# A new issue order on all engines of an eight-core encoder layer, with the constants ahead of the first weight casts and an early table load

**Trace summary.** The page is one execution under the profiler, slowest core; times in us unless marked ns, Lnnn a source line. Parts: engine busy times, 40 slices in busy tenths (PEclk is TensorE's granted clock), DMA queues, the critical chain, the costliest instruction groups (busy, mean ns, idle before and its releaser), DMA issues.

```text
span 2069.6 us, 34804 instructions; the slowest of 8 cores (2063.0 to 2069.6 us)
## 1 busy us (share of the span) xinstructions
PE 2035.1 (98%) x10690; PEld 1010.0 (49%) x10690; DVE 1177.4 (57%) x1814; ACT 915.7 (44%) x1551; POOL 372.2 (18%) x782
## 2 busy tenths in 40 slices
PE   7999999999999999999999999999999999999998
PEld 3444444444444444444454455445565555455554
DVE  4888476625675166742576258634773687345243
ACT  4678557214761256512473147413751584133111
POOL 3323333102221032001210032002200321121000
PEclk9999999999999999999999999999999999999999
DMA  8868779998569883775754486447666747685662
GB/s 184 180 128 183 183 146 200 192 220 261 173 143 217 233 264 119 206 191 188 232 183 153 153 256 210 159 150 225 221 225 197 259 151 223 197 269 187 202 200 97
DMA packets 113910, 401.56 MB, mean 194 GB/s; under 512 B 14265, under 2 KB 14273, under 8 KB 113730
## 3 DMA queue, kind: packets, MB, share of 16 engines
...
## 4 chain that ended last, share of the span: by engine, by line
PE 88%; DMA 3%; DVE 3%; ACT 3%; issue 2%; POOL 1%; DVEq 0%; ACTq 0%; POOLq 0%; SPq 0%
PE ps L500 31%; PE ps L607 29%; PE ps L625 13%; PE ps L585 5%; PE ps L555 4%; DVE xcf L1278 1%; PE ps L460 1%; PE ps L543 1%; DMA wring<-wall 1%; DMA wsc<-wring 1%; DMA x<-xp 1%; PE ps L571 1%; PE ps L650 1%; PE ps L676 1%; DMA ffT<-wst 0%
## 5 line engine op out<-in xcount | busy, mean ns | idle before, releaser
L500 PE MATMUL ps<-xnT,wring 128*128 128x512 bf16 (+2 forms) x2880 | 594.7, 358 | 0.1
L607 PE MATMUL ps<-xnT,wring 128*128 128x512 bf16 (+1 forms) x2816 | 564.7, 359 | 0.9 <-DMA wring<-wall 0.8
L500 PEld LDWEIGHTS ps<-xnT,wring 128*128 128x128 bf16 x2880 | 279.1, 98 | 272.7 <-issue 2.5
L607 PEld LDWEIGHTS ps<-xnT,wring 128*128 128x128 bf16 x2816 | 274.1, 98 | 271.8 <-issue 2.1
L1014 ACT ACTIVATE sgt<-ps 128x512 f32<-128x512 f32 (+2 forms) x198 | 109.6, 554 | 462.8 <-PE ps L607 428.9
L625 PE MATMUL ps<-wring,ffT 128*128 128x512 bf16 x1276 | 279.6, 379 | 0.0
L1413 DVE SCALAR_TENSOR_TENSOR sgt<-sgt,ps 128x512 f32<-128x512 f32 (+2 forms) x198 | 125.1, 632 | 232.1 <-ACT sgt L1014 231.9
L625 PEld LDWEIGHTS ps<-wring,ffT 128*128 128x128 bf16 x1276 | 124.6, 98 | 149.0
L1278 DVE SCALAR_TENSOR_TENSOR xcf<-xa,vecs_sb,xcf 128x512 f32<-128x512 f32 (+2 forms) x240 | 161.7, 674 | 26.8 <-DVE xcf L1278 1.1
L1416 DVE SCALAR_TENSOR_TENSOR ffT<-sgt,ps 128x512 bf16<-128x512 f32 (+2 forms) x198 | 125.9, 636 | 46.0 <-PE ps L607 29.0
L1026 ACT ACTIVATE sgt<-ps 128x512 f32<-128x512 f32 x64 | 37.6, 595 | 191.0 <-PE ps L625 174.0
...
## 6 DMA issues: line engine op xcount, KB each, us to landing
...
```

Of the source, the lines that this page charges most:

```text
L500: ins = e.matmul(ps[:, b, 0:nt], lhsT=wv[:, k, c % 2 * 128:c % 2 * 128 + 128], rhs=rhs(k)[:, 0:nt], start=(k == 0), stop=(k == NCH - 1))
L607: ins = e.matmul(ps[:, b, 0:nt], lhsT=wv[:, k, j % 2 * 128:j % 2 * 128 + 128], rhs=hn_buf(t)[:, k, 0:nt], start=(k == 0), stop=(k == NCH - 1))
```

**Old kernel.**

- time before, median of 3 runs: 2073.29 us (2070.39 to 2073.39)
- the profiled execution's own time: 2071.14 us
- its span, slowest core (core 6): 2069.6 us
- spans of the eight cores: 2063.0 to 2069.6 us
- mean granted TensorE clock of the cores: 0.995 to 0.997
- TensorE matmul busy: 2035.1 us (98% of the span)
- VectorE busy: 1177.4 us (57%)
- ScalarE busy: 915.7 us (44%)
- GpSimd busy: 372.2 us (18%)
- DMA: 401.56 MB, mean 194 GB/s
- chain that ended last: TensorE 88%, DMA 3%, VectorE 3%, ScalarE 3%, issue 2%, GpSimd 1%

**Task.**

```python
def layer(x, ...):
    xn = rmsnorm(x, g_pre_mix)
    xa, ga, u, v, gates = split(xn @ w_in)            # 1024 -> 6 x 1024
    xc, conv_new = causal_conv(xa, conv_prev, conv_w, conv_b)     # width 4
    hseq, h_last = rglru(xc, h0, w_a, b_a, w_x, b_x, lam)  # gates, sqrt(1-a^2), scan
    o_a = (hseq * gelu(ga)) @ w_br_a
    vn = layernorm(gelu(v), ln_g, ln_b)
    o_b = (gelu(u) * spatial_gate(vn, w_s, b_s)) @ w_br_b   # chunks of 128, 8 groups
    g_a, g_b = split(sigmoid(gates))
    mix = (g_a * o_a + g_b * o_b) @ w_out
    x = x + rmsnorm(mix, g_post_mix)
    hn = rmsnorm(x, g_pre_ffn)
    gate, up = split(hn @ w_ffn_in)                   # 1024 -> 2 x 2816
    f = (silu(gate) * up) @ w_ffn_out
    return x + rmsnorm(f, g_post_ffn), h_last, conv_new, vn
```

**Change tried.** The step lists of all five engines are written in another order, over the whole kernel, and the PSUM banks are assigned to match. The steps are the same, with one wait more: the square of the feed-forward output (`fsq`) waits for the root of the tile before. At the start GpSimd makes the constants (`consts`, `zero`) before the first casts, and issues two casts, not five, ahead of the first root; ScalarE's `table()`, a small activation that makes it load the square-root table, stands ahead of the first squares; VectorE scales both of its x parts before it evicts the first transpose; TensorE begins with one conv and one gate product before the v products. Cut to the first lines of each list, one later line of TensorE, and the new wait:

```diff
-banks("xt", RUNS, "012306004561220710331657510263105")
+banks("xt", RUNS, "012372031315664301415432002604011")
...
 TensorE
-            warm(13, 0); warm(6, 1); xtr(0, 0); warm(5, 2); xtr(0, 1); xtr(0, 2); xtr(0, 3); v(0, 0, (0,)); v(0, 1, (0,)); ga(0, 0); v(0, 2, (0,)); ga(0, 1)
-            xa_(0, 0); u(0, 0); xa_(0, 1); v(0, 3, (0,)); v(0, 0, (1,)); u(0, 1); v(0, 1, (1,)); v(0, 2, (1,)); xtr(1, 0); v(0, 3, (1,)); xtr(1, 1); v(1, 0)
+            warm(13, 0); xtr(0, 0); warm(6, 1); xtr(0, 1); warm(5, 2); xtr(0, 2); xtr(0, 3); xa_(0, 0); ga(0, 0); v(0, 0, (0,)); v(0, 1, (0,)); v(0, 2, (0,))
+            xa_(0, 1); ga(0, 1); v(0, 3, (0,)); u(0, 0); v(0, 0, (1,)); v(0, 1, (1,)); v(0, 2, (1,)); xtr(1, 0); v(0, 3, (1,)); u(0, 1); xtr(1, 1); v(1, 0)
...
-                bb(t, 4); ma(t, 4); xa_(t + 1, 1); xa_(t + 1, 2); ma(t, 5); xa_(t + 1, 3); mb(t, 4); bb(t, 5); mb(t, 5); ma(t, 6); gate(t + 1, 0); ba(t, 4)
+                ba(t, 3); ma(t, 4); mb(t, 4); xa_(t + 1, 2); ma(t, 5); xa_(t + 1, 3); ma(t, 6); bb(t, 4); mb(t, 5); gate(t + 1, 0); ba(t, 4); mb(t, 6)
...
 ScalarE, fsq
+                if t > 0:
+                    q.wait_ge(s_rf, R(t - 1 if s < TILES[t - 1].ns else t - 2, s))
...
 ScalarE
-            xl(0, 1); vecs_load(); xl(0, 3); xsq(0, 0); xsq(0, 1); xsc(0, 1); xsq(0, 2); xsq(0, 3); table(); xsc(0, 3); xte_half(); decay(); gae(0, 0)
+            xl(0, 1); vecs_load(); xl(0, 3); table(); xsq(0, 0); xsq(0, 1); xsq(0, 2); xsc(0, 1); xsq(0, 3); xsc(0, 3); xte_half(); xae(0, 0); ve(0, 0, 0)
...
 VectorE
-            xsv(0, 0); xte(0, 0); xte(0, 1); xsv(0, 2); xte(0, 2); xte(0, 3); zero_gates(); vb(0, 0, 0); cv(0, 0); ones_row(); vb(0, 1, 0); vb(0, 2, 0)
+            xsv(0, 0); xsv(0, 2)
+            for j in range(0, 4):
+                xte(0, j)
+            vb(0, 0, 0); cv(0, 0); cv(0, 1); vb(0, 1, 0); zero_gates(); vb(0, 2, 0); vb(0, 3, 0); vb(0, 0, 1); vb(0, 1, 1); ln(0, 0); ones_row(); ln(0, 1)
...
 GpSimd
-            init(0); hin(0, 0); casts(5); hin(0, 1); casts(1); consts(); zero()
-            for j in range(0, 4):
-                rx(0, j)
-            casts(1); rx(1, 0); rx(1, 1); rv(0, 0); rv(0, 1); rx(1, 2); hsv(0, 0); rv(0, 2); casts(2); hsv(0, 1); rx(1, 3); casts(1); rv(0, 3); hin(1, 0)
+            init(0); hin(0, 0); consts(); zero(); casts(2); rx(0, 0); casts(4); rx(0, 1); rx(0, 2); rx(0, 3); hin(0, 1); casts(1); rx(1, 0); rx(1, 1)
+            casts(1); rv(0, 0); rx(1, 2); rv(0, 1); hsv(0, 0); rx(1, 3); rv(0, 2); xcg(0, 0); rv(0, 3); casts(2); xcg(0, 1); casts(1); rv(1, 0); rv(1, 1)
...
 SyncE
-            xl(0, 0); xl(0, 2); xl(1, 0); xl(1, 1); back("ga", 0); back("u", 0); xl(1, 2); xl(1, 3); gates_in(); spat_in(); back("mb", 0); back("ga", 1)
+            xl(0, 0); xl(0, 2); back("ga", 0); xl(1, 0); xl(1, 1); back("u", 0); xl(1, 2); xl(1, 3); gates_in(); spat_in(); spat_samp(); rows_load()
```

More of the change, by code:

```diff
@@ L158 @@
[L158 to L163, removed]
@@ L167 @@
+banks("ba", CHUNKS, "250264107726743772005762305521045132406423023671210676213107134035166575")
+banks("v", VHALF, "701745204576276714754370646736427207747452652324742301204545401076")
+banks("out", [(t, s, n) for t, s in RUNS for n in range(2)], "014501676701456723674523450123456723016767230123452301672367452367")
+banks("ht", RUNS, "051671055710231141551576571416741")
 banks("fg", [(t, j) for t in range(NT) for j in range(NFF)],
-      "7424602464655045574574043404446754757575757473216256535015252525253013734307430705350160046020705275"
@@ L172 @@
[L172 to L175, removed]
+      "6251705165361362460551424274646157026262626261425613521560436236230265525514463463656565027442447115"
+      "31313535356632060037715715712021730512535034127506504411531426163162517205006363717173523523253253")
@@ L176 @@
+banks("fo", [(t, n, s) for t in range(NT) for n in range(2) for s in range(TILES[t].ns)][:-1], "42376501134502761045237621037645276103456345273150246723041076545")
+banks("wsum", [(h,) for h in range(3)], "530")
+banks("add", [(i,) for i in range(3)], "530")
 banks("warm", [(i,) for i in range(3)], "777")
@@ L713, in tensor_program @@
[L713 to L718, removed]
@@ L725, in tensor_program @@
+            sp(2, 5); u(2, 5); u(2, 6); sp(2, 6); sp(2, 7); u(2, 7)
+            for j in range(14, 19):
                 fin(0, j)
[L726 removed]
+            fo(0, 0); fo(0, 1); fin(0, 19); fo(0, 2); fo(0, 3); fin(0, 20); fin(0, 21)
+            for j in range(4, 12):
                 fo(0, j)
[L728 to L729 removed]
@@ L739, in tensor_program @@
+            sp(3, 3); fin(1, 3); sp(3, 4); fin(1, 4); u(3, 5); fin(1, 5); fin(1, 6); sp(3, 5); u(3, 6); sp(3, 6); sp(3, 7); fin(1, 7); fin(1, 8); u(3, 7)
+            for j in range(9, 13):
+                fin(1, j)
+            fo(1, 0); fo(1, 1)
+            for j in range(13, 17):
+                fin(1, j)
+            fo(1, 2)
+            for j in range(17, 21):
+                fin(1, j)
+            fo(1, 3); fin(1, 21)
             for j in range(4, 12):
                 fo(1, j)
-            mb(3, 0); ma(3, 0); ba(3, 0); xtr(4, 0); bb(3, 0); mb(3, 1); ma(3, 1); mb(3, 2); xtr(4, 1); bb(3, 1); out(2, 0); out(2, 1); xtr(4, 2); out(2, 2)
@@ L751, in tensor_program @@
-            fo(2, 3); fin(2, 21)
-            for j in range(4, 12):
+            mb(3, 0); ba(3, 0); bb(3, 0); xtr(4, 0); ma(3, 0); ma(3, 1); mb(3, 1); xtr(4, 1); mb(3, 2); bb(3, 1); xtr(4, 2); out(2, 0); out(2, 1); out(2, 2)
+            xtr(4, 3); out(2, 3); ba(3, 1); mb(3, 3); ma(3, 2); bb(3, 2); xa_(4, 0); bb(3, 3); ba(3, 2); ma(3, 3); xa_(4, 1); mb(3, 4); xa_(4, 2); ba(3, 3)
+            mb(3, 5); bb(3, 4); gate(4, 0); xa_(4, 3); ma(3, 4); ba(3, 4); xa_(4, 4); gate(4, 1); hnt(2, 0); xa_(4, 5); bb(3, 5); ma(3, 5); xa_(4, 6)
@@ L771, in tensor_program @@
-                for j in range(11, 19):
+                bb(t, 7); ga(t + 1, 1); ga(t + 1, 2); gate(t + 1, 4); u(t + 1, 0); ga(t + 1, 3); ga(t + 1, 4); gate(t + 1, 5); u(t + 1, 1); fin(t - 1, 0)
+                ga(t + 1, 5); ga(t + 1, 6); gate(t + 1, 6); ga(t + 1, 7); fin(t - 1, 1); u(t + 1, 2); gate(t + 1, 7); fin(t - 1, 2); fin(t - 1, 3)
+                u(t + 1, 3); sp(t + 1, 0); u(t + 1, 4); sp(t + 1, 1); fin(t - 1, 4); sp(t + 1, 2); sp(t + 1, 3); fin(t - 1, 5); fin(t - 1, 6); u(t + 1, 5)
@@ L772, in tensor_program @@
+                u(t + 1, 6); u(t + 1, 7); fin(t - 1, 7); fin(t - 1, 8); fin(t - 1, 9); sp(t + 1, 4); sp(t + 1, 5); sp(t + 1, 6); fin(t - 1, 10)
+                fin(t - 1, 11); fin(t - 1, 12); sp(t + 1, 7)
+                for j in range(13, 18):
                     fin(t - 1, j)
-                fo(t - 1, 0); fin(t - 1, 19); fin(t - 1, 20); fin(t - 1, 21)
-                for j in range(1, 12):
+                fo(t - 1, 0); fo(t - 1, 1); fin(t - 1, 18); fin(t - 1, 19); fo(t - 1, 2); fo(t - 1, 3); fin(t - 1, 20); fin(t - 1, 21)
@@ new lines, in tensor_program @@
+            for j in range(8, 17):
+                fin(6, j)
+            u(8, 2); u(8, 3); fin(6, 17); fin(6, 18); fin(6, 19); sp(8, 0); fin(6, 20); u(8, 4); sp(8, 1); u(8, 5); sp(8, 2); sp(8, 3); fin(6, 21); u(8, 6)
+            fo(6, 0); sp(8, 4); u(8, 7); fo(6, 1); sp(8, 5); fo(6, 2); fo(6, 3); mb(8, 0); fo(6, 4); fo(6, 5); fo(6, 6); sp(8, 6); fo(6, 7); fo(6, 8)
+            sp(8, 7); ma(8, 0); fo(6, 9); fo(6, 10); fo(6, 11); ba(8, 0); bb(8, 0); mb(8, 1); out(7, 0); out(7, 1); bb(8, 1); ma(8, 1); mb(8, 2); ba(8, 1)
@@ new lines, in tensor_program @@
+            out(7, 2); bb(8, 2); ma(8, 2); ma(8, 3); mb(8, 3); ba(8, 2); mb(8, 4); bb(8, 3); ma(8, 4); hnt(7, 0); bb(8, 4); hnt(7, 1); ma(8, 5); bb(8, 5)
+            bb(8, 6); ba(8, 3); mb(8, 5); ba(8, 4); mb(8, 6); ba(8, 5); bb(8, 7); ma(8, 6); hnt(7, 2); ma(8, 7); ba(8, 6); mb(8, 7); ba(8, 7); fin(7, 0)
+            out(8, 0); out(8, 1); out(8, 2); fin(7, 1); out(8, 3); fin(7, 2); fin(7, 3); hnt(8, 0); hnt(8, 1)
+            for j in range(4, 9):
+                fin(7, j)
+            hnt(8, 2)
@@ L1070, in scalar_program @@
+            ve(2, 2, 1); ve(2, 3, 0); gae(2, 7); ve(2, 3, 1); sqrts(20, 4)
+            for j in range(3, 11):
                 fia(0, j)
-            ue(2, 2); fia(0, 10); ue(2, 3); fia(0, 11); fia(0, 12)
-            for j in range(4, 8):
-                ue(2, j)
-            for j in range(13, 22):
+            ue(2, 2); ue(2, 3); fia(0, 11); ue(2, 4); fia(0, 12); ue(2, 5); fia(0, 13); ue(2, 6); fia(0, 14); ue(2, 7)
+            for j in range(15, 22):
                 fia(0, j)
-            for j in range(0, 4):
-                ev0(0, j)
@@ L1102, in scalar_program @@
-            gae(4, 7); fia(2, 3); ue(4, 2)
-            for j in range(4, 9):
+            fa(1, 0); xsq(4, 0); fa(1, 1); xsq(4, 1); xsc(4, 0); sig(3, 'b', 0); xsc(4, 1); sig(3, 'a', 0); fa(1, 2); xsq(4, 2); fa(1, 3); xsc(4, 2)
+            sig(3, 'b', 1); sig(3, 'a', 1); xsq(4, 3); sig(3, 'b', 2); pna(2, 0); xsc(4, 3); hna(2, 0); pna(2, 1); hna(2, 1); hnb(2, 0); pna(2, 2)
```

(113 more changed lines are left out.)

465 lines of the change are left out of this document (184 added, 281 removed).

**Estimate beforehand.** TensorE was taken to bound the kernel, busy 2035.1 of 2069.6 us. The terms -5 + 1.5 - 4 + 1.5 = -6 us led from 2073.3 to about 2067 us, range 2057 to 2079 us.

**Outcome.** Run time went down by 0.73%.

The kernel after takes 2056.44 us in the median, the kernel before 2071.84 us on the same chip: a ratio of 0.9927, with a 95% interval of 0.9907 to 0.9946, or 15 us less (11 to 19 us). One more run of the kernel after took 2457 us with the clock of one die at 0.82 to 0.83, and such slow runs enter no ratio and no median here. The profiled execution took 2056.44 us; the spans of its cores are 2048.3 to 2054.6 us, against 2063.0 to 2069.6 us.

What follows compares the result with a forecast made beforehand.

Steps and rivals of the forecast that it cites:

- The start: Up to the first products: constants first and only two casts before the first root; minus 5 us, 1.5 us given back.
- an earlier x: At the start: third x part some 5 us sooner, first product near 18 us instead of 22.93 us; minus 5 us.
- later weights: Products after the first need four more pieces, issued later on full DMA engines; 1.5 us given back.
- The step from x to the first product: At the start: the third x part some 5 us sooner was to bring the first product near 18 us.
- The middle: 150 to 600 us: more distance between vector results and their products removes perhaps 4 us of idling; new gaps elsewhere cost 1.5.
- The clock: Whole kernel: reordering can return at most TensorE's 34.5 us of gaps and cannot shorten the products; no gain counted.
- The case for a loss: First 60 us: 5 us more weight stalls; middle: 7 us new waits, nothing won; about 2081 us; slower given 0.17.

**Why the prediction fell short.**

The direction was right, the size was not: I forecast 6 us less, and the change gave 15 us (11 to 19).

**The main cause.** TensorE waits less for the results of the other engines, in most stretches of the kernel. On core 3, the one followed here, it idles 9.9 us less, and the other 4.5 of 14.4 us less are busy time, the same matmuls at a higher clock. Of the 14.4 us, 11.2 us are won before tile 0's last output product ends, and the next product starts at 456 in place of 467 us. The kernel after up to there with the order of before behind it took 0.9953 of the time before (0.9936 to 0.9970); the opposite mixture took 0.9987 (0.9977 to 0.9997). Two parts of one order each bring their own gain.

**The start, net 3.5 us off: about right in size, not in its steps.** I gave 5 us for an earlier x and took 1.5 back for later weights. GpSimd's and ScalarE's early start alone brought 2.5 us (0.9988, 0.9977 to 0.9998); taking it out of the kernel after cost about 1 us by the times and 3.8 us by the spans. The step from x to the first product was wrong: on core 6 the third part of x came 4.8 us sooner, as foreseen, but the first product came at 20.4 us and not at 18, because four casts (2.63 us of issue) stand on GpSimd between the first root and the second. Nor was it the third part of x that the casts in front held up: with six of them put back into the kernel after it still landed at 11.2 us there, and the fourth came late, at 17.2 us (one trace each). And the whole start gained more than this term: on core 3 the work of the first 85 us is done about 6 us sooner. With GpSimd's and ScalarE's start put back about 2 us of it stay (median of six cores): they come with the first steps of the other lists, for which I had no term.

**The middle, net 2.5 us off: the step that failed.** I took the gaps of two windows, 150 to 300 and 300 to 600 us, 9.0 us in all, supposed that less than half of them would close, and added 1.5 us for new ones. On that same core 6 they fell by 6.2 us, to 2.9 us, and no new one over 0.5 us opened. With the clock, the middle was worth about 6 us where I had 2.5: on core 3 the kernel after is about 6.5 us ahead at 150 us and 12 us at 600 us, by the matmuls done. And I left out what lay outside these windows: 1.5 us of idle time between 60 and 150 us and 1.4 us between 1500 and 1900 us on core 3.

**The clock: a term that I put at nothing.** I wrote that an order can return no more than the gaps and cannot shorten the products themselves. It shortened them, by 4.5 us on core 3. A gap costs more than its length where the clock falls with it: behind the 4.12 us wait eight matmuls took 3.23 us at a granted clock of 0.56 and not 1.89 us, 1.3 us more; behind the shorter wait there in the kernel after, 1.94 us, they took 1.89 us.

**The case for a loss** (5 us of stalls on weights, 7 us of new waits, nothing won) adds up to 2085 us, and not to the 2081 us that I wrote. On core 3 the one stall on weights that came took 1.0 us.

**No engine got faster.** VectorE is busy 1175.9 us in place of 1177.4 us. What changed is the distance: over the 56 gates of tiles 2 to 8 (matmuls on a convolution's result, which ScalarE converts to bf16 for them), the time from the end of ScalarE's conversion to the gate's first weight load, taken from both traces, is 4.8 us in the median after and 2.6 us before (medians of the cores). At the gate that waits longest this is seen directly: the convolution ahead of it loses 2.5 us in both kernels, and TensorE waits 4.12 us before and 1.94 us after. That the greater distance is what absorbs the delays everywhere is argued from this; what is shown is only that the order closes the gaps, part by part.

**What a gap is made of.** The largest one behind the start, 4.12 us, comes for more than half from a convolution step of VectorE that took 3.06 us for 0.54 us beside two GpSimd products. With these two held back, and nothing else changed, the wait fell to 1.60 us, and the kernel took 0.9972 of the time before (0.9941 to 1.0003, so by the times no gain is certain). Putting 24 other matmuls ahead of the waiting gate won nothing (1.0008, 0.9997 to 1.0019): the first of them waited 3.49 us for a PSUM bank that the same delayed convolution kept full. So this gap wasn't closed by any work put into it; it takes work whose operands and banks don't come through the engine that is late. The change didn't remove the contention: in the kernel after the next step of the same convolution takes 3.29 us for 0.75 us, again beside two GpSimd products. Whether holding these back would win there too is open.

**Open.** Which of the moves within 60 to 467 us carries how much wasn't separated, nor the order from the new bank tables; the steps there depend on one another through banks and buffers.
